# Channel sums of the long convolution in a PSUM bank of their own, decay products in two banks, and another order on VectorE

### What does this kernel compute?

```python
q, zf_fwd, zf_bwd, inp, og, hy, gates = jnp.split(proj, IN_SPLITS, axis=-1)
# branch a: forget gates ("decays") in two directions, then a gated linear scan
def forget(z):
    zh = heads(z, HGRN_DK)
    logf = jnp.log(lbh + (1.0 - lbh) * jax.nn.sigmoid(zh))
    k = (1.0 - lbh) * jax.nn.sigmoid(-zh)
    return logf, k
...
# branch b: a long convolution by way of the spectrum
hy = centred_short_conv(hy, conv_w, conv_b)
x0, x1, v = jnp.split(hy, 3, axis=-1)
...
y_b = x0 * bidirectional_fftconv(v * x1, h_f, h_b, hyena_bias)
y_b = jnp.einsum('blc,cd->bld', y_b, w_branch_b)
```

### What was edited?

The channel sums go to bank 2, columns 0 to 63. Inverse product g waits for ScalarE's copy of the rows of g-1 in place of VectorE's `branch_rows`; that wait moves to the channel sums. The decay products alternate between banks 0 and 1, and product j waits for ScalarE to have taken product j-2, where it was j-3. In the loop over the decay slots VectorE does `branch_rows(j)` ahead of `keyed(j)`.

```diff
@@ inverse(g)
                 pe.wait_ge(S["y_spectrum"], g + 1)
                 if g:
-                    pe.wait_ge(S["yb_ready"], g)
+                    pe.wait_ge(S["u_spectrum_copied"], spectral("rows", g - 1))
                 else:
                     pe.wait_ge(S["rows_taken"], 2)
@@ channel_sums(g)
                 pe.wait_ge(S["u_spectrum_copied"], spectral("rows", g))
+                if g:
+                    pe.wait_ge(S["yb_ready"], g)
+                else:
+                    pe.wait_ge(S["hy_dve"], 16)
                 for c in range(2):
-                    last = mm(ps[:, 7, 256 + c * OWN:256 + (c + 1) * OWN], YP[:, tile(c)], rep[:, 0:OWN])
+                    last = mm(ps[:, 2, c * OWN:(c + 1) * OWN], YP[:, tile(c)], rep[:, 0:OWN])
                 last.then_inc(S["spectrum_product"], 1)
@@ TensorE, decay slots
             for j in range(8):
-                if j < 3:
-                    pe.wait_ge(S["hy_dve"], (14, 16, 16)[j])
+                if j < 2:
+                    pe.wait_ge(S["hy_dve"], 14)
                 else:
-                    pe.wait_ge(S["channels_taken"], j - 2)
-                channels(j, j % 3)
+                    pe.wait_ge(S["channels_taken"], j - 1)
+                channels(j, j % 2)
                 spectral_steps(8 + j)
@@ ScalarE, take_decays(j)
-                src = ps[:, (0, 1, 2, 0, 1, 2, 0, 1)[j], :]
+                src = ps[:, j % 2, :]
@@ VectorE, branch_rows(g)
-                V.tensor_tensor(YBO[:, 2 * g:2 * g + 2, :], ps[:, 7, 256:256 + 2 * OWN].rearrange("p (c t) -> p c t", c=2),
+                V.tensor_tensor(YBO[:, 2 * g:2 * g + 2, :], ps[:, 2, 0:2 * OWN].rearrange("p (c t) -> p c t", c=2),
                                 X0O[:, 2 * g:2 * g + 2, :], ALU.mult).then_inc(S["yb_ready"], 1)
@@ VectorE, decay slots
             for j in range(7):
+                branch_rows(j)
                 keyed(j)
-                branch_rows(j)
                 spectral_products(j + 2)
```

### Where does the old version spend its time?

One profiled execution on the slowest core, in us unless ns is written; L12 is line 12 of the kernel. 1 busy time (PEld: TensorE's weight loads), 2 busy tenths in 40 slices (PEclk: granted clock), 3 DMA queues, 4 the chain that ended last, 5 costly groups with the idle time before them and its releaser, 6 DMA issues.

```text
span 710.4 us, 10478 instructions; the slowest of 8 cores (697.0 to 710.4 us)
## 1 busy us (share of the span) xinstructions
PE 565.7 (80%) x4146; PEld 440.3 (62%) x4146; DVE 344.0 (48%) x741; ACT 308.0 (43%) x511; POOL 395.4 (56%) x224
## 2 busy tenths in 40 slices
PE   3998899999989999999999998666995874122324
PEld 3766798886977888888856786555983541000111
DVE  1535465706655674557554247433165019844340
ACT  4571665846445565556476455322641412100000
POOL 2989372372787899879946566223530004775530
PEclk9999899999999999999999999887997996555555
DMA  8879431272999999996557987144759996999991
GB/s 234 256 243 298 125 116 64 69 253 73 289 265 273 293 271 284 266 284 200 186 176 237 279 278 236 60 179 130 233 178 271 317 378 216 322 337 328 325 376 62
DMA packets 44357, 164.43 MB, mean 231 GB/s; under 512 B 5188, under 2 KB 5588, under 8 KB 43284
## 3 DMA queue, kind: packets, MB, share of 16 engines
q1 hardware_dynamic: 32532, 116.75, 54.0%
q0 software_dynamic: 11344, 44.39, 18.9%
q10 hardware_dynamic: 432, 2.62, 1.1%
HBM read 162.56 MB, written 1.18 MB: 230 GB/s over the span
## 4 chain that ended last, share of the span: by engine, by line
PE 53%; DMA 24%; DVE 12%; ACT 6%; issue 3%; POOL 2%; DVEq 0%; SPq 0%; ACTq 0%; POOLq 0%
PE ps L1289 51%; DMA ring<-in_stream 7%; DMA big<-in_peer_u,big 6%; DMA big<-in_stream 3%; DMA high_ring<-in_peer_v,big 3%; DMA big<-in_peer_v,big 2%; DVE ps L2337 2%; ACT ring_hi L1815 2%; POOL big L577 2%; DMA big<-in_filt 1%; DMA x<-in_x 1%; PE ps L1589 1%; DVE ps L2305 1%; DVE big L2332 1%; DVE big L1114 1%
## 5 line engine op out<-in xcount | busy, mean ns | idle before, releaser
L1354 POOL TENSOR_TENSOR ring_lo<-ring,ring_hi 128x1024 fp32r<-128x1024 f32 x128 | 309.2, 2441 | 173.1 <-ACT ring_hi L1815 172.8
L1289 PE MATMUL ps<-h_both,ring_hi 128*128 128x512 f32 (+1 forms) x800 | 219.9, 346 | 5.2 <-DVE ffn_lo L2345 3.3
L1815 ACT CAST ring_hi<-ring 128x1024 fp32r<-128x1024 f32 x128 | 132.4, 1050 | 110.5 <-DMA ring<-in_stream 75.2
L1289 PE MATMUL ps<-h_both,ring_lo 128*128 128x256 f32 x608 | 170.9, 281 | 0.0
L1289 PE MATMUL ps<-big 128*32 128x256 f32 (+13 forms) x1036 | 91.8, 387 | 88.1 <-DMA big<-in_peer_v,big 75.0
L1289 PEld LDWEIGHTS ps<-h_both,ring_hi 128*128 128x128 f32 x800 | 137.9, 190 | 32.9 <-issue 8.4
L1289 PEld LDWEIGHTS ps<-big 128*32 128x32 f32 (+6 forms) x1036 | 53.8, 149 | 121.7 <-DMA big<-in_peer_v,big 48.5
L1289 PEld LDWEIGHTS ps<-h_both,ring_lo 128*128 128x128 f32 x608 | 115.3, 190 | 0.3
L1289 PE MATMUL ps<-ring_hi,h_both 128*128 128x512 f32 (+1 forms) x320 | 81.7, 340 | 0.0
L1289 PE MATMUL ps<-big,aux 128*32 128x256 f32 (+3 forms) x400 | 54.4, 465 | 19.8 <-DVE big L1062 17.0
L1289 PEld LDWEIGHTS ps<-ring_hi,h_both 128*128 128x128 f32 x320 | 55.5, 189 | 8.5 <-issue 2.2
(11 more groups left out here) (294 smaller groups left out, 651.8 us busy)
## 6 DMA issues: line engine op xcount, KB each, us to landing
ring<-in_stream SPq DMA_DIRECT2D x142, 512.0 KB, 6.4
big<-in_stream SPq DMA_DIRECT2D x66, 512.0 KB, 8.4
high_ring<-in_stream SPq DMA_DIRECT2D x10, 512.0 KB, 18.4
big<-in_cmp_values POOLq DMA_DIRECT2D x2, 1024.0 KB, 13.7
x<-in_x SPq DMA_DIRECT2D x2, 512.0 KB, 5.8
big<-in_fdecay POOLq DMA_DIRECT2D x1, 1024.0 KB, 6.6
big<-in_w POOLq DMA_DIRECT2D x1, 1024.0 KB, 8.8
wrow<-in_post POOLq DMA_DIRECT2D x2, 512.0 KB, 8.3
```

The source lines that it names most:

```text
L1289: return nc.tensor.matmul(out, lhsT, rhs, start=start, stop=stop, skip_group_check=True)
L1354: P.tensor_tensor(rest_place(h), raw_place(h), rounded_place(h).bitcast(fp32), ALU.subtract).then_inc(S["split_lo"], 1)
L1815: A.copy(rounded_place(h), raw_place(h)).then_inc(S["split_hi"], 1)
```

### What were the times without the change?

| | us |
|---|---|
| median of 3 runs | 714.48 |
| lowest, highest | 710.97, 714.82 |
| the profiled execution's own time | 712.19 |
| its span, on its slowest core (core 2) | 710.4 |
| spans of the other cores | 697.0 to 708.5 |
| TensorE matmul busy (share of the span) | 565.7 (80%) |
| VectorE busy | 344.0 (48%) |
| ScalarE busy | 308.0 (43%) |
| GpSimd busy | 395.4 (56%) |

### Did it help?

Change in run time: -3.5%.

The changed kernel takes 689.97 us (median), the one before 716.62 us on the same chips: a ratio of 0.9645 with a 95% interval of 0.9604 to 0.9687, or 22 to 28 us less. The profiled execution took 693.77 us; its cores span 679.2 to 692.0 us.

The account below looks back on a forecast made before the run. TensorE was taken to bound the decay slots, where the change acts. Waits 17.0 plus clock 5.1 minus 2 for new waits gave 20 us off 714.5, so 694.5 us, range 688 to 702.

Parts of the forecast that it names:

- That the waits go away: TensorE, decay slots: with the channel sums in their own bank, three waits before inverse products vanish, 17.0 us.
- The second gain, the clock: Matmul groups behind TensorE's three stalls run faster without them: 1.6 + 2.7 us, and 0.8 us estimated for the third.
- The deduction for new waits: Decay slots: 2 us taken off the gain for small new waits, VectorE needing about 6.4 us per 10 us slot.
- That nothing behind eats the gain: After the decay slots: transfers have room at 500 to 515, later loads come earlier, the tail moves as a block.
- The way to the other side: Six later decay slots: product j waits for ScalarE's j-2, 4 us each, 24 us back, about 718 us; given little.

### Why was the prediction right, and where its sizes were off?

**The cause.** TensorE stood still three times for 5.7 us, 17.0 us in all, ahead of the second to fourth inverse product of the long convolution. It waited for a read of 0.22 us on VectorE (of the convolution's channel sums, which lay in the bank that the inverse writes). That read stood in line behind the scans over the decays, and these waited for ScalarE to take the decay product which TensorE had just ended: 3 us of the first wait went by until ScalarE was done and 2.4 us until the scans were. Behind each wait TensorE ran for a while at a lower clock, 0.50 to 0.63 of full speed, which cost another 6.0 us. The stretch with these three waits, from the first channel sums to the fourth, went from 52.2 us to 29.1 us, 23.1 us less as the median of the cores, and 22 us or more on each. With the waits kept but filled with matmuls whose results are not used it took 46.1 us, which splits the 23.1 us into 6.0 us of clock and 17.0 us of waits. The kernel went from 716.62 to 689.97 us, a ratio of 0.9645 (0.9604 to 0.9687), or 22 to 28 us, and the 23.1 us lie in that.

**That the waits go away: right.** The prediction read from VectorE's rows that the spectral products an inverse needs are done before the wait begins. After the change no wait on that read is left. What it did not see is that the change removes the wait twice over. With VectorE's new order alone (the read ahead of the scans), banks and waits as before, the three waits were 0.41 us each, the stretch 30.6 us, and the kernel's ratio 0.9584 (0.9469 to 0.9699). With the new banks and the moved wait alone, VectorE's order as before, the stretch was 29.1 us and the ratio 0.9658 (0.9536 to 0.9781). With the wait put back while the new banks stayed, the 17.0 us of waits were back and the stretch was 52.9 us. The prediction gave the bank the whole credit and did not speak of the order.

**The second gain, the clock: right in kind, short by a little.** It took 1.6 + 2.7 us from two groups that were slower behind a wait and guessed 0.8 us for the third, 5.1 us in all. The filled waits measured 6.0 us. What fell short is the guess: the third group took 3.64 us before and 1.93 us after, 1.7 us and not 0.8. Its base of 2.99 us for a group at full clock, read behind a wait of 2.8 us, held (3.00 us after the change), but by the luck of the core: on five of the other seven cores that group took 4.4 to 4.7 us.

**The deduction for new waits: wrong.** It took 2 us off for small new waits. There were none: the three inverses had their operand 1.9, 1.6 and 1.2 us early, and no wait on another engine appeared between the first and the fourth channel sums. (For this the prediction reckoned 6.4 us of VectorE for the scans and the spectral products in a slot; the rows of the kernel before add up to 6.0 us.) The sum should have read 17.0 + 6.0 = 23 us; with 2 us too much taken off and 0.9 us too little for the clock it read 20, and 694.5 us where 689.97 us were measured. Both lie inside its range of 688 to 702 us, but a gain of 20 us lies below the measured 22 to 28, and 23 us lie in it. Both misses went the same way, and the range was wide enough for them.

**That nothing behind eats the gain: right.** From the fourth channel sums to the first attention level it is 34.0 us in both kernels. The next stretch, where the transfers are full, went from 58.5 to 60.8 us, which looks like 2.3 us given back. But the kernel with the wait put back, as slow as before in the decay slots, has 60.6 us there too (on the six cores whose clock stayed up), and that with filled waits 60.3 us; the cores of the kernel before lay between 57.5 and 62.6 us. So it looks like scatter from one execution to another rather than a price of the change; with one trace of each kernel that isn't shown further.

**The way to the other side: it did not come, but it was nearer than the prediction read.** Two banks would have cost time if a decay product had to wait until ScalarE took the one two slots back. The prediction gave this little weight, as ScalarE takes a product about 2 us after its end. On core 2 of the changed kernel that holds for products 0 to 3: ScalarE was done with product 0 at 444.46 and product 2 began at about 457.3, 13 us later; it was done with product 3 at 473.57 and product 5 began at about 479.7, 6 us later. But product 4, ahead of which ScalarE loads a function table, was taken 5.6 us after its end, 2.6 us before product 6 began, and on core 7 only 0.7 us before. No wait of TensorE on ScalarE shows on any core.

The wait stood where it did because engines must be kept apart by bank and not only by address: the Trainium skill says so in PSUM — Partial Sum Buffer, section "PSUM bank collisions raise a hardware error", and no run here shows a collision. By that rule a small result which shares a bank with a large one ties its reader to the writer of the large one, and the wait on that reader, 17.0 us in three, is what this case's trace shows.

### What carries over to other kernels?

Where two engines hand work back and forth, look at what the program puts ahead of the short operation that releases the other engine: a read of 0.22 us cost 5.7 us each time since it stood behind work that needed the waiting engine's latest result. Moving such a read ahead by one line gave 21.6 of the 23.1 us here, so try it before giving up a bank. Fewer buffers can be free of charge and still near their limit: look at the smallest margin over all slots and cores (here 0.7 us) and not at the first ones (13 us). When a wait on TensorE is priced, add what the group behind it loses by the clock: a third on top of the waits in this case (6.0 on 17.0 us).

### What did the runs show of the hardware?

Behind a wait of 5.7 us, in which TensorE was busy for 0.08 us, the granted clock was 0.63 and, behind the second, 0.50 of full speed, that is 1.2 GHz for all of the group; the same group took 4.60 and 5.65 us in place of 3.00 us. With matmuls of no use in 4.56 us of each wait, so that the idle rest was 1.2 us, the clock stayed at 1.00. The Trainium skill puts it in TensorE: Matmul & The Clock Gate, section "What's actually happening": "the default state is throttled, and activity releases the throttle". The trace agrees: 0.50 to 0.63 behind the waits in which TensorE stood idle, 1.00 behind those in which it worked.

A wait of 2.81 us, the one ahead of inverse 0, which every kernel here has, goes either way: in the same execution of the changed kernel the group of 24 behind it took 3.00 us on cores 2 and 5 and 4.4 to 5.65 us on the six others. So the price of a wait of this length is not the same from core to core, while those of 5.7 us slowed every core and those of 0.41 us slowed none.
